# Two of the eight S5 output-table turns computed on GpSimd beside VectorE

### Which function is being tuned?

```
def _s5_scan(u, s0, A, B, C, d, dt):            # per group
    A_bar = exp(dt * A); B_bar = ((A_bar - 1) / A) * B
    # blocks of frames, state carried from one to the next
    states = linear_scan(A_bar, B_bar @ u, s)
    y = real(C @ states) + d * u
    return y, s_last
# S5 mixer: u = x @ w_in; z = gelu(y) @ w_out; val * sigmoid(gate)
```

### What does the change do?

GpSimd computes the turns 5 and 7, with a temporary of its own in the place of an input table that has been used by then (`w_at[3]`). VectorE computes the other six. What read or waited for all eight turns now also waits for GpSimd's count.

```diff
+        o_tmp_pool = at("s5_otmpp", [P, CL, QT, GC], w_at[3])
...
+            sp_.wait_ge(s("s5_pool"), POOL_O)
...
-                sp_.wait_ge(s("s5_pool"), 3 + half)
+                sp_.wait_ge(s("s5_pool"), POOL_O + 1 + half)
...
-        O_ORDER = (0, 2, 4, 6, 1, 3, 5, 7)
-        O_TURNS = 8
+        O_ORDER = (0, 2, 4, 6, 1, 3)
+        O_TURNS = len(O_ORDER)
+        O_POOL = (5, 7)
+        POOL_O = 2 + 3 * len(O_POOL)
...
+            pool.wait_ge(s("s5_par"), PAR_A)
+            pool.wait_ge(s("y"), Y_U)
+            pool.wait_ge(s("s5_fill"), 8)
+            for k, turn in enumerate(O_POOL):
+                dst, first, second = o_turn(turn)
+                if k:
+                    pool.wait_ge(s("s5_pool"), 2 + 3 * k)
+                g.tensor_tensor(dst, *first, ALU.mult).then_inc(s("s5_pool"), 1)
+                g.tensor_tensor(o_tmp_pool[:], *second, ALU.mult).then_inc(s("s5_pool"), 1)
+                pool.wait_ge(s("s5_pool"), 2 + 3 * k + 2)
+                g.tensor_tensor(dst, dst, o_tmp_pool[:], ALU.add).then_inc(s("s5_pool"), 1)
+
             pool.wait_ge(s("x_done"), 16)
             g.memset(mm_[:, G // 2:G], 0.0).then_inc(s("m_zero"), 1)
...
-                pool.wait_ge(s("s5_pool"), 2 + half)
+                pool.wait_ge(s("s5_pool"), POOL_O + half)
...
-            act.wait_ge(s("s5_pool"), 6)
+            act.wait_ge(s("s5_pool"), POOL_O + 4)
...
-                    pe.wait_ge(s("o_c"), o_done_no(O_ORDER.index(i + 1)))
+                    if i + 1 in O_POOL:
+                        pe.wait_ge(s("s5_pool"), 2 + 3 * (O_POOL.index(i + 1) + 1))
+                    else:
+                        pe.wait_ge(s("o_c"), o_done_no(O_ORDER.index(i + 1)))
```

### What does the profiler show before the change?

How to read it: one execution, slowest core, us unless ns; L and a number is a source line. 1 busy time by engine, 2 the same in 40 slices (tenths; PEclk the granted TensorE clock), 3 DMA queues, 4 the chain that set the end, 5 groups by cost and what they waited for, 6 DMA issues and landing times.

```text
span 1408.2 us, 17515 instructions
## 1 busy us (share of the span) xinstructions
PE 1236.4 (88%) x6913; PEld 966.1 (69%) x6913; DVE 991.6 (70%) x1057; ACT 706.8 (50%) x637; POOL 127.1 (9%) x190
## 2 busy tenths in 40 slices
PE   5899999699889999999369737899978999999975
PEld 5898889477467777777259627777845777777752
DVE  5895564776848888888598895423465688887857
ACT  4562322311448777777321716512353877777750
POOL 2001000000310000000400110000004000000012
PEclk9999999599899999999769968999989999999997
DMA  9622110161689999998733690531048799999937
GB/s 259 234 69 66 56 66 7 21 219 66 236 310 366 406 378 399 390 383 311 234 90 127 91 114 3 210 121 60 1 180 317 285 400 401 396 389 393 379 105 198
DMA packets 90063, 307.57 MB, mean 218 GB/s; under 512 B 32120, under 2 KB 50164, under 8 KB 77588
## 3 DMA queue, kind: packets, MB, share of 16 engines
q1 hardware_dynamic: 74260, 252.59, 50.7%
q0 software_dynamic: 15744, 54.18, 12.2%
HBM read 267.49 MB, written 36.90 MB: 216 GB/s over the span
## 4 chain that ended last, share of the span: by engine, by line
PE 75%; DVE 14%; DMA 4%; issue 2%; ACT 2%; POOL 1%; SPq 0%; DVEq 0%; ACTq 0%; POOLq 0%
PE ps L2554 20%; PE ps L2556 20%; PE ps L2555 20%; PE ps L823 2%; PE ps L1950 2%; PE ps L848 2%; DMA raw<-in_w_in_ab 1%; DMA ygat<-yg,slot 1%; PE ps L2667 1%; PE ps L1948 1%; DVE hf L2446 1%; PE ps L867 1%; PE ps L2665 1%; PE ps L2634 1%; DVE s_jtmp L1739 1%
## 5 line engine op out<-in xcount | busy, mean ns | idle before, releaser
L755 DVE TENSOR_TENSOR wlo<-raw,whi 128x4096 fp32r<-128x4096 f32 x92 | 405.6, 4423 | 119.2 <-ACT whi L658 118.6
L658 ACT ACTIVATE whi<-raw 128x4096 fp32r<-128x4096 f32 x92 | 333.3, 3627 | 48.1 <-PE ps L2556 20.4
L2554 PE MATMUL ps<-whi,xet_lo 128*96 128x512 f32 x528 | 212.9, 403 | 8.5 <-issue 8.3
L2556 PE MATMUL ps<-whi,xet_hi 128*96 128x512 f32 x528 | 209.3, 396 | 0.0
L2555 PE MATMUL ps<-wlo,xet_hi 128*96 128x512 f32 x528 | 209.0, 396 | 0.0
L2554 PE MATMUL ps<-ft_hi,wlo 128*128 128x288 f32 x512 | 158.7, 310 | 4.9 <-DVE wlo L2296 3.5
L2555 PE MATMUL ps<-ft_lo,whi 128*128 128x288 f32 x512 | 155.3, 303 | 0.0
L2556 PE MATMUL ps<-ft_hi,whi 128*128 128x288 f32 x512 | 154.9, 303 | 0.0
L2554 PEld LDWEIGHTS ps<-whi,xet_lo 128*96 128x96 f32 x528 | 87.2, 165 | 47.8 <-issue 13.7
L2556 PEld LDWEIGHTS ps<-whi,xet_hi 128*96 128x96 f32 x528 | 85.9, 163 | 37.2
L2555 PEld LDWEIGHTS ps<-wlo,xet_hi 128*96 128x96 f32 x528 | 86.1, 163 | 35.2 <-issue 1.1
(11 more groups left out here) (456 smaller groups left out, 1959.4 us busy)
## 6 DMA issues: line engine op xcount, KB each, us to landing
raw<-in_moe_w_gate SPq DMA_DIRECT2D x32, 2048.0 KB, 9.4
raw<-in_moe_w_up SPq DMA_DIRECT2D x32, 2048.0 KB, 9.6
raw<-in_moe_w_down SPq DMA_DIRECT2D x32, 2048.0 KB, 11.3
yg<-ysb POOLq DMA_DIRECT2D x32, 384.0 KB, 8.9
xe<-xg POOLq DMA_DIRECT2D x28, 384.0 KB, 7.7
raw<-in_w_in_ab SPq DMA_DIRECT2D x16, 512.0 KB, 6.8
xg<-zeros POOLq DMA_DIRECT2D x4, 1536.0 KB, 13.6
raw<-in_w_out_s SPq DMA_DIRECT2D x3, 2048.0 KB, 11.0
```

Of the source, the lines that this page charges most:

```text
L658: sa.activation(whi[q][:], raw[home][:], ACT.Copy).then_inc(s(f"hi{q}" + L), 1)
L755: v.tensor_tensor(wlo[q][:], raw[home][:], whi[q][:].bitcast(F32), ALU.subtract).then_inc(s(f"lo{q}" + L), 1)
L2554: te.matmul(out, l_lo, r_hi, start=first, stop=False)
L2556: return te.matmul(out, l_hi, r_hi, start=False, stop=last)
```

### How long did it take before?

| | before |
|---|---|
| median of 3 runs | 1407.22 us (1405.02 to 1411.2) |
| profiled execution: time, span | 1409.71 us, 1408.2 us |
| PE busy | 1236.4 us (88%) |
| DVE (VectorE) busy | 991.6 us (70%) |
| ACT (ScalarE) busy | 706.8 us (50%) |
| POOL (GpSimd) busy | 127.1 us (9%) |
| chain that ended last, by engine | PE 75%, DVE 14%, DMA 4%, issue 2%, ACT 2%, POOL 1% |

### Faster or slower?

Change in run time: +0.33%.

| | before | after |
|---|---|---|
| median on the chip (13 runs each) | 1410.84 us | 1415.01 us |
| ratio to before | | 1.0033, 95% interval 1.0022 to 1.0045 |
| profiled execution: time, span | 1409.71, 1408.2 us | 1413.56, 1412.0 us |
| DVE / POOL busy | 991.6 / 127.1 us | 994.9 / 143.5 us |

The kernel became slower, by about 4 us: the medians lie 4.2 us apart, and the ratio stands for 4.7 us (interval 3.1 to 6.3). The median of before is over all runs beside which the two were compared; the first three gave 1407.22.

What follows compares the result with a forecast made beforehand. The prediction took the kernel to be bound by VectorE where the change acts: 7.0 us saved against 10 to 12.6 us lost to GpSimd's competition, about 4 us longer, giving 1411 us, range 1406 to 1416.5.

Steps and rivals of the forecast that it cites:

- VectorE's path sets the end one for one: Turns of the output table, scan joins, ScalarE's state copy, output products: gapless chain, VectorE's gain or loss moves the end equally.
- a turn is worth 3.51 us: Each output-table turn on VectorE's chain takes 3.51 us; six turns in place of eight take 7.0 us off.
- two stretched operations before the change: VectorE's product at 780.16 (2.07 us, neighbour 1.24) and join at 813.87 (1.20 instead of 0.80), both across GpSimd operations.
- an estimated 1.7 to 2.1 us lost beside each GpSimd operation of 1024 elements: VectorE's estimated cost per GpSimd two-operand operation in the moved turns, from 0.83 us for 512 elements, 0.40 for 256.
- the forecast 10 to 12.6 us: Claimed total cost to VectorE of GpSimd's six operations in the two moved turns.
- The forecast net of about 4 us: Claimed lengthening of the kernel: 10 to 12.6 us cost by GpSimd's six operations against 7.0 saved.
- The way to a faster kernel, shared access: GpSimd's operations over 128 partitions share access, stalls under 1 us each, kernel near 1402 us; faster by over 0.5%: 0.07.
- the side of the tables: Later table blocks come from GpSimd around 805 to 810; their matrices land long before the state copy, not setting the end.

### Why was the prediction right?

The main cause: GpSimd's six operations on two operands held VectorE up by 11.0 us on the path that sets the end, and two turns fewer gave back only 7.06 us. In the trace after the change six VectorE operations took 2.84, 2.96, 3.39, 2.84, 2.95 and 3.38 us, where 1.23, 1.22 and 1.22 are normal: 1.61, 1.74 and 2.17 us lost by the first three, within 0.01 the same by the others, 11.0 us in all. VectorE's stretch of turns grew from 29.08 to 33.08 us, and the kernel took 1.0033 times its time before (interval 1.0022 to 1.0045), 4.7 us by this ratio and 4.2 by the medians.

- That VectorE's path sets the end one for one held. With two turns left to clears the stretch shrank by 7.06 us, the first output product came 7.04 us earlier, and the kernel took 0.9952 of its time before (0.9934 to 0.9970), about 6.8 us less. The first output product shows the one for one closely, the kernel's time only within its interval of 4.2 to 9.3 us.
- That a turn is worth 3.51 us held: two turns left out gave 7.06.
- That GpSimd shuts VectorE out until it has ended, read from two stretched operations before the change, held, and for operations over all 128 partitions too. With VectorE at its eight turns and six such operations of GpSimd added for nothing, the stretch grew by 10.1 us and the kernel took 1.0082 of before (1.0054 to 1.0110). With twelve clears instead it took 0.9988 (0.9969 to 1.0007) and no VectorE operation beside the clears grew, so it is not GpSimd's work as such, nor its writes, that shuts VectorE out. That it is the reading and not the arithmetic was argued, not tried.
- The size, an estimated 1.7 to 2.1 us lost beside each GpSimd operation of 1024 elements, was near: the products cost 1.61 and 1.74, the sum 2.17, and the six together 11.0, inside the forecast 10 to 12.6 us. But the two losses it was scaled up from, 0.83 us for 512 elements and 0.40 for 256, give only 1.6 to 1.7 us, 10 us for the six, and a net loss of about 3 us; no row supports the 2.1. The forecast net of about 4 us met the measured 4.00 in the stretch because the sums cost more than the products, which no step of the prediction foresaw. That closeness is in part luck.
- The way to a faster kernel, shared access with under 1 us lost each, did not happen: in the trace the two engines alternate, VectorE's operation ending 1.09 us after GpSimd's and GpSimd's 1.8 to 2.2 us after VectorE's.
- That the side of the tables does not set the end held, though one time in it was off: GpSimd's two turns were done at 801.56, not 805 to 810. TensorE's blocks started at 809.81 instead of 803.67, since VectorE's own turn 1 came later. The matrices' DMAs were issued from 821.6 to 844.4 us (before: 814.5 to 837.2) and took at most 5.0 us to land, some 7 us before the output products started; these waited until 856.38 for ScalarE's copy of the states.
- The predicted 1411 us was 4 us over the first three runs of before, 1407.22; over the larger set before has a median of 1410.84, and the same 4 us stand on that. So the 4 us between the predicted 1411 and the measured 1415.01 come mostly from the base and not from the mechanism.

The Trainium skill, "SBUF — State Buffer", section "Who interferes with whom", makes the same distinction: a VectorE instruction with two SBUF inputs contends with a GpSimd instruction that reads SBUF, "not with one that only writes it". This case's traces agree: 2.84 us for a product beside a GpSimd product, 1.22 beside a clear.

The Trainium skill, "GPSIMD Engine Reference", section "Engine selection", gives elementwise work to VectorE and calls GpSimd about 2 times slower with two inputs. In the alternation here GpSimd's product had 1.8 us to itself between VectorE's operations (787.40 to 789.19), where VectorE's product takes 1.14 on the chain: 1.6 times as long, less than the page has. GpSimd's sum had 2.2 us where VectorE's takes 1.15, 1.9 times as long, near the page's figure.

### What carries over to other kernels?

Before work with two operands in SBUF goes to an idle GpSimd, look in the trace for a VectorE operation that grew beside a GpSimd operation: if the two shut each other out, the move adds GpSimd's longer operation to VectorE's path and can pay only where VectorE has slack, which no run here tried. Here each 3.5 us turn taken off cost 5.5 us. Clears on GpSimd were free beside VectorE's two-operand operations.

### What was not expected of the hardware?

GpSimd's in-place sum cost VectorE more than GpSimd's products: 2.17 us against 1.61 and 1.74, on the table whose rows of one turn lie apart. An in-place sum on the contiguous spare place, with both inputs the same, cost 1.69 (2.91 less 1.22). Which of the two, the strides or the second tensor, makes the difference was not tried.

The profile's length of a GpSimd operation seems to hold its wait: the sums show 3.24 and 3.22 us, about one VectorE operation of 1.1 us more than the time in which VectorE stood still.
